# One prompt's projections ahead of the main loop, the others' inside its down-projections, and the weights of the main loop through one ring

### What does this kernel compute?

```python
def mixer_block(h, pos, norm_g, w_in, b_gate, sink, w_attn_out, w_fourier, w_out):
    z = rms_norm(h, norm_g) @ w_in                       # 1024 -> 3328
    q, k, v, u, g = jnp.split(z, SPLITS, axis=-1)
    ...
    a = window_attention(rope(q), rope(k), v, sink) @ w_attn_out
    f = fourier_mix(u) @ w_fourier                       # FFT over the sequence and over 128 channels
    gates = jax.nn.sigmoid(g + b_gate)
    merged = gates[..., :D_MODEL] * a + gates[..., D_MODEL:] * f
    return merged @ w_out

def sq_relu_mlp(h, norm_g, w_up, w_down):
    t = rms_norm(h, norm_g) @ w_up                       # 1024 -> 4096
    return jnp.square(jax.nn.relu(t)) @ w_down           # 4096 -> 1024

# trunk: h = concat(16 meta rows, x); h += mixer_block(h); h += sq_relu_mlp(h); rms_norm(h)
# x_prompt is 16 x 2048 x 1024, x_sample is 2 x 8192 x 1024
```

### What does the change do?

The work of the first part is done in another order. Only the meta rows and the first prompt (17 tiles) and its transform stay ahead of the loop. The 16 tiles of the second prompt with 30 of the sample's, then the second transform, then the other 36 tiles of the sample and the sample's transform are cut into steps (transposes, u, q, k and v, permutation, one transform step), and the steps are spread over the down-projections of blocks 0 to 7, which have 64 places of four matmuls each. Gate, attention-output, Fourier-output and output weights are no longer kept in SBUF: they are cast to bf16 scratch in HBM, like the MLP's weights before, and all weights are read for each block through one ring of seven 512 KB chunks, 48 chunks to a block (32 before). The buffer of the transposed input of a block is single instead of double.

```diff
-    tiles = [dict(sq=2, src=xsr[LS - HALO:LS, :], n=128, nu=128, uto=[], kvb=0, qt=None)]
...
-    place = {}
-    for (F, i0, i1) in ((FS, ends[2] + 4, i_m), (FP[0], i_m + 2, N + 2)):
-        where = [(i, q) for i in range(i0, i1) for q in range(4)]
...
-    in_tail = [(FP[1], m) for m in range(len(FP[1].steps))]
...
+    tiles = [dict(sq=0, src=meta[:, :], n=128, nu=NMETA, uto=[(s, u_p[s, 0:NMETA, :]) for s in range(2)], kvb=18,
+                  qt=None)]
+    tiles += [tile_p(0, j) for j in range(16)]
+    segs = [(0, len(tiles))]
+    EARLY = 30
+    for k in range(16):
+        tiles.append(tile_p(1, k))
+        tiles += [tile_s(17 + j) for j in range(EARLY * k // 16, EARLY * (k + 1) // 16)]
+    segs.append((segs[-1][1], len(tiles)))
+    keys = [dict(sq=2, src=xsr[LS - HALO:LS, :], n=128, nu=128, uto=[], kvb=0, qt=None)] + [tile_s(j) for j in range(17)]
+    rest = [tile_s(j) for j in range(17 + EARLY, 64)]
     for k, t in enumerate(keys):
+        tiles += [t] + rest[len(rest) * k // 18:len(rest) * (k + 1) // 18]
     tiles.append(dict(sq=2, src=xsr[DSEQ:LS, :], n=16, nu=16, uto=[(2, u_s[DSEQ:LS, :])], kvb=None, qt=None))
...
+    def tile_slots(i0, i1):
+        out = [("prime", i0, 0)]
+        for i in range(i0, i1 + 2):
+            if i < i1:
+                out.append(("T", i, 0))
+            if i0 <= i - 2 and i - 2 in ki:
+                out.append(("P", i - 2, 0))
+            if i0 <= i - 1 < i1:
+                out.append(("U", i - 1, 0))
+                if i - 1 in qi:
+                    out.append(("Q", i - 1, 0))
+                if i - 1 in ki:
+                    out.append(("K", i - 1, 0))
...
+    PTS = 64
+    fill = {}
+    def spread(steps, p0, p1):
+        at = [p0 + (p1 - p0) * k // len(steps) for k in range(len(steps))]
+        for k, s in enumerate(steps):
+            if s[0] == "K":
+                j = steps.index(("P", s[1], 0))
+                if at[j] // PTS > at[k] // PTS:
+                    at[k:j] = [at[j] // PTS * PTS] * (j - k)
+        for p, s in zip(at, steps):
+            fill.setdefault((p // PTS, p % PTS), []).append(s)
+    spread(tile_slots(*segs[1]), 0, 164)
+    spread([("F1", F1, segs[1][1])], 165, 166)
+    spread(F1.of("A"), 168, 190)
+    spread(F1.of("B"), 192, 236)
+    spread(tile_slots(*segs[2]), 256, 366)
+    spread([("F1", FS, segs[2][1])], 367, 368)
+    spread(FS.of("A"), 370, 420)
+    spread(FS.of("B"), 440, 480)
+    spread(FS.of("C"), 482, 497)
...
+    RING = 7
...
+    ring = [A.alloc([128, 2048], BF16) for _ in range(RING)]
...
+    RTF, RMF, RFF = ("tf", banks[4:6]), ("mf", banks[6:8]), ("ff", banks[4:8])
...
+    def pool_cast(e, k):
+        def cast(dst, src, g):
+            e.dma_start(out=dst.rearrange("p (a b) -> p a b", b=1024),
+                        in_=src.rearrange("p (a b) -> p a b", b=1024)).then_inc(S_cast[g].sem, 16)
+        if k < 8:
+            cast(wg_bf[k], w_g[k], k // 4)
+        elif k < 12:
+            e.dma_start(out=waf_bf[k - 8, :, 0:1024], in_=w_ao[k - 8, :, :]).then_inc(S_cast[2].sem, 16)
+        elif k < 16:
+            cast(wout_bf[k - 12], w_out[k - 12], 3)
+        elif k < 32:
+            cast(wup_bf[k - 16], w_up[k - 16], k // 4)
+        else:
+            cast(wdn_bf[k - 32], w_dn[k - 32], k // 4)
...
+    chunks, chunk_no = [], {}
+    for st in range(12):
+        for c in range(8):
+            chunks.append(("g", st, c))
+            if c % 2 == 0:
+                chunks.append(("af", st, c // 2))
+        chunks += [("out", st, k) for k in range(4)] + [("up", st, k) for k in range(16)] + [("dn", st, k) for k in range(16)]
...
+    def load_chunk(e, n):
+        kind, st, k = chunks[n]
+        src, first, k = chunk_src(n)
+        if st == 0:
+            g = (first + k) // 4
+            e.wait_ge(S_cast[g].sem, 16 * 4)
+            if g == 2:
+                e.wait_ge(S_wfs.sem, S_wfs.after(3))
+        if n >= RING:
+            pk, ps_, pi = chunks[n - RING]
+            if pk == "g":
+                filled(e, ("gf", ps_, pi))
+            elif pk == "af":
+                filled(e, ("f", ps_, 2 * pi + 1))
+            elif pk == "out":
+                filled(e, ("o", ps_, 3, 1))
+            elif pk == "up":
+                filled(e, ("up", ps_, 2 * pi + 1))
+            elif pi % 8 == 7:
+                filled(e, ("dn", ps_, pi // 8, 3))
+            else:
+                e.wait_ge(S_dnu.sem, S_dnu.after(ps_ * 14 + pi // 8 * 7 + pi % 8))
+        e.dma_start(out=ring[n % RING][:, :], in_=src[k, :, :]).then_inc(S_ring[n % RING].sem, 16)
...
+            for (kind, x, m) in tile_slots(*segs[0]):
+                pe_slot(e, kind, x, m)
+            for m in range(len(F0.steps)):
+                pe_fourier(e, F0, m, RALL)
...
+                for hf in range(2):
+                    for i in range(8):
+                        landed("dn", st, hf * 8 + i)
+                        if hf == 0:
+                            e.wait_ge(S_sqr.sem, S_sqr.after(st * 32 + i * 4 + 3))
+                        for t in range(4):
+                            if i == 0:
+                                take(e, RDN, ("dn", st, hf, t))
+                            b, u = PS.at(("dn", st, hf, t))
+                            for f in range(4):
+                                ins = e.matmul(b.tile[:, :], lhsT=actT[:, i * 4 + f, t * 128:(t + 1) * 128],
+                                               rhs=chunk("dn", st, hf * 8 + i, f * 512, 512), start=(i == 0 and f == 0),
+                                               stop=(i == 7 and f == 3))
+                            if i == 7:
+                                ins.then_inc(b.full, 1)
+                            elif t == 3:
+                                ins.then_inc(S_dnu.sem, 1)
+                            for (kind, x, m) in fill.get((st, hf * 32 + i * 4 + t), []):
+                                pe_slot(e, kind, x, m)
...
+                for k in range(12):
+                    load_chunk(e, nxt)
+                    nxt += 1
+                if st + 1 < NS:
+                    load_qkv(st + 1)
+                    if st % 4 != 3:
+                        load_fT(st + 1)
+                for k in range(4 + 16):
+                    load_chunk(e, nxt)
+                    nxt += 1
+                if st + 1 < NS:
+                    load_xnT(st + 1)
+                for p in range(PTS):
+                    for (kind, x, m) in fill.get((st, p), []):
+                        sp_slot(e, kind, x, m)
+                    if p % 4 == 3 and nxt < len(chunks):
+                        load_chunk(e, nxt)
+                        nxt += 1
+                if st + 1 < NS and st % 4 == 3:
+                    load_fT(st + 1)
```

More of the change, by code:

```diff
@@ L350, in freed, with take @@
         e.wait_ge(b.free, u + 1)
-    def take(e, ring, key):
-        b, u = PS.take(ring, key)
+    def take(e, ring_, key):
+        b, u = PS.take(ring_, key)
         if u:
@@ L389, in build_program @@
     ui, ki, kj, qi = [{i: n for n, i in enumerate(l)} for l in (has_u, has_k, has_ks, has_q)]
+    assert len(has_k) == TABS
+    stop = {i: i1 for (i0, i1) in segs for i in range(i0, i1)}
     uo, n_uo = {}, [0, 0, 0]
@@ L530, in folded_u, with pe_transposed @@
         copy(Wu[:, kt, 508:512].rearrange("p (g c) -> p g c", g=4), src[:, :, 127:128]).then_inc(b.free, 1)
+    def pe_transposed(e, i):
+        n = tiles[i]["n"]
+        e.wait_ge(S_xn.sem, S_xn.after(i))
+        for hf in range(2):
+            b = take(e, RT1 if i < segs[0][1] else RTF, ("T", i, hf))
+            for k in range(4):
+                kt = hf * 4 + k
+                ins = e.matmul(b.tile[:, k * 128:k * 128 + n], lhsT=xns[i % 3][0:n, kt * 128:(kt + 1) * 128],
+                               rhs=ident[0:n, 0:n], start=True, stop=True)
+            ins.then_inc(b.full, 1)
@@ new lines, in pe_u, with pe_q @@
+    def pe_u(e, i):
+        nu, xt = tiles[i]["nu"], xnTs[i % 3]
+        for hf in range(2):
+            freed(e, ("T", i, hf))
+        if i in ui:
+            b = take(e, RM1 if i < segs[0][1] else RMF, ("u", i))
+            for kt in range(8):
+                ins = e.matmul(b.tile[0:nu, :], lhsT=xt[:, kt, 0:nu], rhs=Wu[:, kt, :], start=(kt == 0), stop=(kt == 7))
+            ins.then_inc(b.full, 1)
+    def pe_q(e, i):
+        b = take(e, RM1 if i < segs[0][1] else RMF, ("q", i))
+        for g in range(4):
+            for kt in range(8):
+                ins = e.matmul(b.tile[:, g * 128:(g + 1) * 128], lhsT=Wqkv[:, kt, g * 128:(g + 1) * 128],
+                               rhs=xnTs[i % 3][:, kt, :], start=(kt == 0), stop=(kt == 7))
+        ins.then_inc(b.full, 1)
@@ new lines, in pe_vk @@
+    def pe_vk(e, i):
+        n, nu, xt = tiles[i]["n"], tiles[i]["nu"], xnTs[i % 3]
+        b = take(e, RM1 if i < segs[0][1] else RMF, ("vk", i))
+        for kt in range(8):
+            e.matmul(b.tile[0:n, 0:128], lhsT=xt[:, kt, 0:n], rhs=Wqkv[:, kt, 640:768], start=(kt == 0), stop=(kt == 7))
```

(273 more changed lines are left out.)

1761 lines of the change are left out of this document (736 added, 1025 removed).

### What does the profiler show before the change?

One profiled execution on the slowest core, in us unless ns is written; L12 is line 12 of the kernel. 1 busy time (PEld: TensorE's weight loads), 2 busy tenths in 40 slices (PEclk: granted clock), 3 DMA queues, 4 the chain that ended last, 5 costly groups with the idle time before them and its releaser, 6 DMA issues.

```text
span 3030.6 us, 49221 instructions; the slowest of 8 cores (3014.0 to 3030.6 us)
## 1 busy us (share of the span) xinstructions
PE 2693.0 (89%) x16118; PEld 1350.3 (45%) x16357; DVE 1344.3 (44%) x1906; ACT 1072.0 (35%) x2109; POOL 601.3 (20%) x700
## 2 busy tenths in 40 slices
PE   5777767754679999999999999999999999999998
PEld 3444446433234444444444444444444444444453
DVE  3655544433435362444625345263353624446242
ACT  3656544433232341413424143241322414234131
POOL 2343233532411120201202012120111201112000
PEclk9999988976689999999999999999999999999999
DMA  7676789696974434343352443423434243433523
GB/s 198 212 216 198 248 247 234 166 211 184 168 151 138 140 105 151 106 142 120 125 177 75 131 132 131 159 91 133 127 134 149 98 153 111 139 125 119 160 84 118
DMA packets 162914, 455.14 MB, mean 150 GB/s; under 512 B 34965, under 2 KB 55725, under 8 KB 161907
## 3 DMA queue, kind: packets, MB, share of 16 engines
q1 hardware_dynamic: 142303, 381.14, 39.1%
q0 software_dynamic: 17200, 59.13, 9.6%
q10 hardware_dynamic: 3168, 11.72, 1.0%
HBM read 400.03 MB, written 96.72 MB: 164 GB/s over the span
## 4 chain that ended last, share of the span: by engine, by line
PE 67%; SPq 2%; issue 2%; DVE 1%; ACT 1%; POOL 1%; DMA 0%; another core or an unknown queue 0%; DVEq 0%; ACTq 0%; POOLq 0%
PE ps L1373 22%; PE ps L1359 19%; PE ps L1311 10%; PE ps L1342 3%; PE ps L1320 2%; PE ps L1325 2%; PE ps L1267 2%; SPq L1404 2%; PE ps L1240 2%; PE ps L1294 1%; PE ps L1334 1%; DVE xn L1549 1%; PE ps L1260 1%; ACT L1490 0%; POOL sb L1633 0%
## 5 line engine op out<-in xcount | busy, mean ns | idle before, releaser
L1373 PE MATMUL ps<-sb,sb 128*128 128x512 bf16 x3000 | 661.2, 379 | 4.2
L1359 PE MATMUL ps<-sb,sb 128*128 128x512 bf16 x2688 | 616.2, 384 | 5.8 <-DMA sb<-wup_bf 5.8
L1373 PEld LDWEIGHTS ps<-sb,sb 128*128 128x128 bf16 x3072 | 299.7, 98 | 365.6 <-issue 5.9
L1359 PEld LDWEIGHTS ps<-sb,sb 128*128 128x128 bf16 x2688 | 264.2, 99 | 329.1 <-issue 23.5
L1562 DVE TENSOR_TENSOR sb<-ps,sb 128x512 f32<-128x512 f32 x192 | 131.2, 689 | 614.8 <-PE ps L1373 567.1
L1613 DVE TENSOR_TENSOR sb<-sb 128x512 bf16<-128x512 f32 x384 | 258.6, 702 | 301.2 <-ACT sb L1532 298.5
L1532 ACT ACTIVATE sb<-ps 128x512 f32<-128x512 f32 x384 | 225.4, 598 | 431.8 <-PE ps L1359 400.6
L1311 PE MATMUL ps<-sb,sb 128*128 128x512 bf16 x1536 | 349.2, 381 | 0.0
L1633 POOL TENSOR_TENSOR sb<-sb,sb 128x512 bf16<-128x512 bf16 x184 | 210.7, 1165 | 677.3 <-ACT sb L1481 677.3
L1659 POOL TENSOR_TENSOR mT<-sb,sb 128x512 bf16<-128x512 f32 x96 | 121.2, 1263 | 1104.3 <-DVE sb L1596 1104.3
L1469 ACT ACTIVATE xn<-sb 128x1024 bf16<-128x1024 f32 x48 | 50.1, 1045 | 636.0 <-DVE sb L1562 636.0
(11 more groups left out here) (128 smaller groups left out, 2722.5 us busy)
## 6 DMA issues: line engine op xcount, KB each, us to landing
sb<-wup_bf SPq DMA_DIRECT2D x192, 512.0 KB, 3.2
sb<-wdn_bf SPq DMA_DIRECT2D x192, 512.0 KB, 3.3
sb<-xsr SPq DMA_DIRECT2D x81, 512.0 KB, 5.0
sb<-xp SPq DMA_DIRECT2D x64, 512.0 KB, 8.0
yp<-sb SPq DMA_DIRECT2D x32, 512.0 KB, 3.8
xnT_scr<-sb SPq DMA_DIRECT2D x48, 256.0 KB, 6.7
sb<-xnT_scr SPq DMA_DIRECT2D x12, 1024.0 KB, 14.2
us<-u_s SPq DMA_DIRECT2D x19, 432.0 KB
```

What stands on the lines that cost most here:

```text
L1359: ins = e.matmul(b.tile[:, :], lhsT=wups[j % 3][:, kt, (f % 2) * 128:(f % 2 + 1) * 128], rhs=xnT[st % 2][:, :, kt, :], start=(kt == 0), st ...
L1373: ins = e.matmul(b.tile[:, :], lhsT=actT[:, i * 4 + f, t * 128:(t + 1) * 128], rhs=wdns[j % 4][:, f, :], start=(i == 0 and f == 0), stop=( ...
```

### How long did it take before?

| | before |
|---|---|
| median of 3 runs | 3034.74 us (3033.4 to 3046.04) |
| profiled execution: time, span of its slowest core | 3032.14 us, 3030.6 us |
| TensorE (PE) busy | 2693.0 us, 89% |
| VectorE, ScalarE, GpSimd busy | 1344.3, 1072.0, 601.3 us |
| mean granted TensorE clock, by core | 0.953 to 0.957 |
| moved by DMA | 455.14 MB, mean 150 GB/s |
| HBM read, written | 400.03 MB, 96.72 MB |
| PE busy tenths, 40 slices of 75.8 us | 5777767754679999999999999999999999999998 |
| PE clock tenths | 9999988976689999999999999999999999999999 |
| DMA busy tenths | 7676789696974434343352443423434243433523 |

### What was predicted before the run?

PE was taken to bound the loop. Loop start 300 us, loop of before 2205, moved work 350 and waits 85 summed to 2940 us, given as 2945, between 2870 and 3045 us.

### Did it help?

The edit cost 0.51% of the run time.

The changed kernel takes 3055.37 us (median of 9 runs) beside 3046.04 us of the kernel before; the ratio is 1.0051, with a 95% interval of 1.0032 to 1.0069. Some runs of both kernels were disturbed; without them the medians are 3053.1 and 3035.2 us, and the ratio leaves them out. So the change made the kernel slower by half a per cent, where 2945 us was forecast.

A forecast was written before the change was run, and what follows sets the result against it.

The forecast's parts named there:

- 20 us for the casts ahead of the loop: Ahead of the loop: casts of more weights press into this stretch and add 20 us to a loop start near 300 us.
- Loop shortened by moving the idle part: Ahead of the loop PE is badly filled, busy 503 us to 740 us; moving work starts the loop 525 us earlier.
- 350 us for the moved work at full clock: In the loop: 400 us of PE work moves in from the front and takes about 350 us at full clock.
- Waits in the loop, 85 us: In the loop: 85 us for late DVE and ACT copies, the sample's double-buffered transform, and chunk loads queuing at block starts.
- The ring keeps up: In the loop: weights need some 137 GB/s against 223 GB/s moved in the front part, so loads mostly keep pace.
- The strongest way to a slower kernel: Loads stop behind y and x, 10 us in each of 11 blocks; steps cost 80 us more; together 3060 us.
- The loop of before, 2205 us: The old kernel's loop, counted back from the second block's down-projection to a start near 825 us, lasts 2205 us.
- The bandwidth check: Weights in the loop: 25.2 MB per 183 us, some 137 GB/s, set against 223 GB/s moved in the front part.

### Why was the prediction wrong?

**The step that failed: 20 us for the casts ahead of the loop.** The prediction let the loop start near 300 us, with 150 us for the tiles, 70 us for the transform, 20 us for the first attention and 20 us "because the casts of more weights press into this stretch". The casts cost 103 us, 72 of them ahead of the loop and nearly all of the rest in its first block. With 30 of the 32 casts of the MLP's weights left out, the changed kernel took 2952.8 us in place of 3055.4, started its loop at 298.7 us in place of 370.9, and its first down-projection at 428.4 us in place of 533.2.

**The main cause of the measured outcome** is this DMA work: the one-time casts of the MLP's weights (float32 in HBM to bf16 in HBM) cost the changed kernel 103 us and the kernel before 50 us, and without them the changed kernel is 36 us faster. They are a fixed amount. Sixteen of them, with the DMA engines nearly to themselves (95.0% of the engines' time from 262 to 332 us), took from 250 to about 333 us, 5 us each; 32 are thus some 165 us of all 16 engines, an estimate from that. The order of before had 803 us ahead of its loop for them, spread the first sixteen over 335 to 693 us, and had its gate and output weights in SBUF when the other sixteen ran under the first block; there the 30 casts cost 50 us (2988.4 against 3038.0 us). The new order has 371 us ahead of the loop, in which the DMA engines are busy for 0.89, and a first block that streams every weight through the same engines. Moving the casts did not help: behind the transform's last step the kernel took 3051.4 us, since PE waited 93.3 us at the end of the first part; behind that boundary it took 3044.7 us, since the first block waited 94 us for its gate and output weights. The first down-projection started at 533, 531 and 528 us in the three orders.

The Trainium skill says in "Trainium Kernel Development and Optimization", Key Constraints, that transfers issued from the sync, scalar and GpSimd queues all run on the same 16 DMA engines and interleave. By that rule another queue is no way out, and the trace agrees: between 190 and 300 us GpSimd's queue held 71.2% of the engines' time and the sync engine's 14.6%. The Trainium skill's page "DMA: Bandwidth & Descriptors", section Queues, rings and completion order, adds that an engine takes turns between its queues packet by packet. With the casts issued in the first block its gate loads did move beside them, but one product waited 48.9 us for its chunk; how the turns fell is not shown here.

**Loop shortened by moving the idle part: a mechanism that held.** Without the casts the new order beats the old by 36 us (2952.8 against 2988.4 us). The reason given, that PE was badly filled ahead of the loop, is right: that part had 549 us of PE work in 804 us (core 7 of the profiled execution, whose matmul records are complete; so below). But making it some 430 us shorter removed only 42 us of PE's idle time there (255 us before, 213 us after), because what stayed, the chain of one prompt's tiles and transform behind the casts, is the badly filled part.

**350 us for the moved work at full clock: 18 us too low.** PE's busy time ahead of the loop fell by 391 us (549 to 158 us), near the 400 forecast, and in the loop rose by 368 us (2171 to 2538 us). The prediction took 12% off for the higher clock, and 6% came. The mean granted clock ahead of the loop fell from 0.86 to 0.72, as the transform with its 0.50 stayed there, and in the loop it fell from 0.99 to 0.97; which steps kept the rest of the gain was not looked into.

**Waits in the loop, 85 us: the right number, in part by luck.** PE's idle time in the loop rose by 84 us (55 to 139 us), but 31.4 us of it is one wait of the first block for a chunk that came late behind the casts, which this term did not name. That leaves 53 us at most for the waits that it did name.

**The ring keeps up: held.** The last four blocks, which carry no moved work, lasted 185.6, 181.5, 181.5 and 179 us in the changed kernel and 184, 184, 185.5 and 179 us before, though each now reads 48 chunks in place of 32. The strongest way to a slower kernel was put at the starts of blocks, 10 us in each of 11, and at 80 us more for the steps; it did not happen. Its sum is also not the 3060 us that the prediction gives: 2945 + 110 + 80 is 3135. The slower kernel came from the casts, which that sentence did not name.

**The loop of before, 2205 us: some 20 us too low.** It was taken to start near 825 us; it started at about 804 and lasted 2225 us. Only the length enters the forecast's sum, so nothing cancels it. Put together, the loop's start was 71 us late against 300 us, and its length was 2677 us against 2640: 20 us from the loop of before, 18 from the moved work, 1 less in the waits.

**The bandwidth check was made in the wrong place.** The prediction compared the loop's 137 GB/s of weights with 223 GB/s moved ahead of it. The question was the time of the DMA engines in the shortened part. They were busy for 0.77 of 803 us there before, and the casts of the MLP's weights, with those of the gate and output weights, now had to fit into less than half that time.

### What carries over to other kernels?

When a part of a kernel is shortened by moving compute out of it, list the DMA work that has to stay in it and lay the time that it holds the DMA engines against the new length; here 32 casts, an estimated 165 us of all 16 engines, met a part forecast at 300 us and a first block that streams all its weights. A cast from HBM to HBM is to be priced by the time that it holds the DMA engines, not by the bytes of its result. An issue that stands between steps is not paced by them unless its own engine waits in them: look in the timeline whether the issues come one by one or in one run.

### What did the runs show of the hardware?

- Sixteen casts, each from 128 x 2048 float32 to 512 KB of bf16 in HBM, held the DMA engines at a share near 1 for about 80 us, 5 us each, with 107 to 133 GB/s counted from 260 to 320 us; plain loads of 512 KB landed within 3.2 to 3.7 us of their issue in the loop.
- The end of the first part's code block stood until GpSimd's outstanding casts had landed: with the sixteen issued just ahead of it PE waited 93.3 us there, with the same casts issued behind it 17.5 us, and 18.9 us where they were issued long before it, 20.8 us where 30 of the 32 were left out.
- Where PE waited long its clock was low too: in the changed kernel between 190 and 345 us, busy for 24 of 155 us, it was granted 0.50, and a 512-column matmul of the transform's first steps (L627) took 634 ns there in the median, where the same line's shortest in the kernel took 377 ns.
